# Last block of a mixer and expert kernel: where TensorE's bias products, one wait and the second tile's turns stand

## The edit

1. The two bias steps of PE are split and moved: `rel` is turned after va0, and `f` is made in the middle of va1, behind its fourth k.
2. The wait for all copies, which stood ahead of the loop, is cut: only the older tiles are waited for there. The wait for vb1, qT0, qT1, kT0 and kT1 stands behind the lead of step 0, and this lead has two chunks of za0 in place of one (the front of step 0 has one fewer).
3. `turn_y(1)` stands between out0 and out1, not between out1 and out2.

No instruction of another engine is changed, and none is added or removed on PE.

```diff
-    lead = front + (1 if h < S_HEADS else 0)
+    lead = front + (2 if h == 0 else 1 if h < S_HEADS else 0)
...
-                pe.wait_ge(loaded_second, 4 * 16)
-                pe.wait_ge(rel_ready, 1)
-                dst = open_bank("rel")
-                done(pe.transpose(dst[0:33, 0:S_HEADS], s_rel[0:S_HEADS, :], ident[0:S_HEADS, 0:S_HEADS]), "rel")
-                copied(pe, plan, "rel")
-                dst = open_bank("f")
-                done(pe.matmul(dst[0:S_HEADS, 0:384], s_relT[0:33, :], buckets[0:33, :], start=True, stop=True), "f")
-                for u in ("va", "vb"):
-                    for t in range(NT):
-                        token_tile(u, t)
+                def bias_rows():
+                    pe.wait_ge(loaded_second, 4 * 16)
+                    pe.wait_ge(rel_ready, 1)
+                    dst = open_bank("rel")
+                    done(pe.transpose(dst[0:33, 0:S_HEADS], s_rel[0:S_HEADS, :], ident[0:S_HEADS, 0:S_HEADS]), "rel")
+
+                def bias_table():
+                    copied(pe, plan, "rel")
+                    dst = open_bank("f")
+                    done(pe.matmul(dst[0:S_HEADS, 0:384], s_relT[0:33, :], buckets[0:33, :], start=True, stop=True), "f")
+
+                token_tile("va", 0)
+                bias_rows()
+                token_tile("va", 1, k1=4)
+                bias_table()
+                token_tile("va", 1, k0=4)
+                for t in range(NT):
+                    token_tile("vb", t)
...
-                copied(pe, plan, "qbA", "qbB", "kbA", "kbB", "va0", "va1", "vb0", "vb1", "qT0", "qT1", "kT0", "kT1")
+                copied(pe, plan, "qbA", "qbB", "kbA", "kbB", "va0", "va1", "vb0")
...
                     chunks(lead)
+                    if h == 0:
+                        copied(pe, plan, "vb1", "qT0", "qT1", "kT0", "kT1")
                     if h < S_HEADS:
                         first_stage(h)
...
                 for t in range(NT):
-                    if t:
-                        turn_y(t)
                     copied(pe, plan, f"yT{2 * t}", f"yT{2 * t + 1}")
                     for n in range(2):
+                        if (t, n) == (0, 1):
+                            turn_y(1)
                         dst = open_bank(f"out{2 * t + n}")
```

## What the kernel has to compute

```python
h = rms_norm_2(x, norm_w)
qa, ka, va, za, qb, kb, vb, zb, gl_a, gl_b = jnp.split(h @ w_in, SPLIT_POINTS, axis=-1)
qa, ka = rms_norm_2(split_heads(qa, 8), q_norm_w), rms_norm_2(split_heads(ka, 8), k_norm_w)
oa = moba_attention(qa, ka, split_heads(va, 8), rel_bias)      # softmax(q k / 8 + bias of the distance)
ob = stick_breaking_attention(split_heads(qb, 8), split_heads(kb, 8), split_heads(vb, 8))
ya = (merge_heads(oa) * silu(za)) @ w_up_moba
yb = (merge_heads(ob) * silu(zb)) @ w_up_sb
x = x + (sigmoid(gl_a + gb[:D]) * ya + sigmoid(gl_b + gb[D:]) * yb) @ w_out
```

## The kernel as it stood

| | us |
|---|---|
| median of 3 runs | 1051.71 |
| lowest, highest | 1049.93, 1052.14 |
| the profiled execution's own time | 1053.72 |
| its span, first to last instruction | 1051.5 |
| PE busy in it | 1031.5 (98%) |
| DVE, ACT, POOL busy | 397.2, 279.3, 97.9 |

### Profiler output for the unedited kernel

The page is one execution under the profiler, slowest core; times in us unless marked ns, Lnnn a source line. Parts: engine busy times, 40 slices in busy tenths (PEclk is TensorE's granted clock), DMA queues, the critical chain, the costliest instruction groups (busy, mean ns, idle before and its releaser), DMA issues.

```text
span 1051.5 us, 12900 instructions
## 1 busy us (share of the span) xinstructions
PE 1031.5 (98%) x4599; PEld 535.9 (51%) x4599; DVE 397.2 (38%) x970; ACT 279.3 (27%) x540; POOL 97.9 (9%) x144
## 2 busy tenths in 40 slices
PE   8999999999999999999999999999999999999998
PEld 4787654333333434777654333333334756855443
DVE  2362343443344441452343444344431221445221
ACT  4355331111111113354341111111112004565200
POOL 1320221000000002210220000000000200000000
PEclk9999999999999999999999999999999999999999
DMA  8646258999999997245258999999979626842000
GB/s 294 223 147 253 80 200 307 411 411 413 412 411 411 414 368 241 74 176 225 81 201 324 412 411 413 413 411 412 414 300 368 253 29 148 324 161 80 0 1 40
DMA packets 95325, 280.44 MB, mean 267 GB/s; under 512 B 15957, under 2 KB 29699, under 8 KB 86960
## 3 DMA queue, kind: packets, MB, share of 16 engines
q1 hardware_dynamic: 90208, 273.27, 68.5%
q0 software_dynamic: 5072, 6.56, 1.8%
HBM read 286.99 MB, written 4.72 MB: 277 GB/s over the span
## 4 chain that ended last, share of the span: by engine, by line
PE 88%; SPq 7%; DMA 2%; ACT 1%; issue 1%; DVE 1%; DVEq 0%; ACTq 0%
PE bank L935 17%; PE bank L1523 11%; PE bank L964 9%; PE bank L1051 9%; PE bank L886 6%; SPq L598 5%; PE bank L1254 5%; PE bank L1066 4%; PE bank L875 3%; PE bank L1501 3%; PE bank L1672 3%; PE bank L1541 3%; PE bank L1657 3%; DMA ring<-in_w 2%; SPq L604 1%
## 5 line engine op out<-in xcount | busy, mean ns | idle before, releaser
L935 PE MATMUL bank<-ring,arena 128*64 128x512 f32 x1024 | 228.5, 596 | 1.5 <-DMA ring<-in_w 1.5
L935 PEld LDWEIGHTS bank<-ring,arena 128*64 128x64 f32 x1024 | 71.1, 137 | 132.8 <-issue 124.1
L964 PE MATMUL bank<-ring,arena 128*64 128x512 f32 x512 | 116.9, 598 | 0.0
L1523 PE MATMUL bank<-ring,xfT 128*128 128x512 f32 x256 | 113.4, 596 | 0.0
L1051 PE MATMUL bank<-ring,xfT 128*128 128x384 f32 (+2 forms) x256 | 96.1, 526 | 2.5 <-DMA ring<-in_w_in 2.5
L886 PE MATMUL bank<-arena 128*128 128x512 bf16 x384 | 93.3, 379 | 0.0
L1694 ACT ACTIVATE arena<-bank 128x512 bf16<-128x512 f32 (+1 forms) x64 | 38.2, 597 | 190.4 <-PE bank L964 190.4
L2025 DVE TENSOR_TENSOR arena<-bank,arena 128x512 f32<-128x512 f32 x60 | 41.5, 691 | 119.4 <-ACT arena L1694 119.4
L1523 PEld LDWEIGHTS bank<-ring,xfT 128*128 128x128 f32 x256 | 47.4, 190 | 55.5 <-issue 55.0
L964 PEld LDWEIGHTS bank<-ring,arena 128*64 128x64 f32 x512 | 33.9, 136 | 68.4 <-issue 68.4
L1051 PEld LDWEIGHTS bank<-ring,xfT 128*128 128x128 f32 x256 | 47.7, 192 | 40.0 <-issue 26.6
(11 more groups left out here) (383 smaller groups left out, 1161.6 us busy)
## 6 DMA issues: line engine op xcount, KB each, us to landing
ring<-in_w SPq DMA_DIRECT2D x256, 512.0 KB
ring<-in_w SPq DMA_DIRECT2D x64, 1024.0 KB, 12.7
ring<-in_w_in SPq DMA_DIRECT2D x14, 2048.0 KB, 19.8
ring<-in_w_in SPq DMA_DIRECT2D x8, 1536.0 KB, 13.9
ring<-in_w_out SPq DMA_DIRECT2D x6, 2048.0 KB
x_store<-x POOLq DMA_DIRECT2D x4, 512.0 KB, 6.1
ring<-in_w_up_moba SPq DMA_DIRECT2D x1, 2048.0 KB
ring<-in_w_up_sb SPq DMA_DIRECT2D x1, 2048.0 KB
```

Of the source, the lines that this page charges most:

```text
L935: ins = pe.matmul(bank[5][CELL * e:CELL * (e + 1), :], xg[:, par, 4 * h + k, at:at + CELL], view[:, e, :, k, :], start=(h == 0 and k == 0) ...
L964: ins = pe.matmul(bank[5 + n][CELL * e:CELL * (e + 1), :], turned[:, par, c, CELL * e:CELL * (e + 1)], down_view(s)[:, e, c, n * HALF:(n + ...
L1523: ins = pe.matmul(dst[:, :], xfT[:, k, t * P:(t + 1) * P], w[:, k, :], start=(k == 0), stop=(k == KD - 1))
```

## On the chip

Change in run time: +0.60%.

The changed kernel takes 1057.46 us (median of 4 runs, 1056.45 to 1058.29) against 1051.62 before: a ratio of 1.0060, with an interval of 1.0048 to 1.0073. It is slower by 5.8 us. The profiled execution has a span of 1056.0 us and a time of 1058.29.

A forecast was written before the change was run, and what follows sets the result against it. PE, busy for 98% of the span, was taken as the bound. A stall with clock fall, +4.92, less 0.95 for the turns gave +3.97 us, so 1055.7 against the median 1051.71; range 1053.0 to 1058.0.

The forecast's parts named there:

- the likeliest case: Late f makes PE idle 6.0 us ahead of r0 and the clock falls: +3.97 us, 1055.7; chance 0.45.
- The bias chain: f, SP's write to skew, its read back, then DVE's first logits: all 9.0 us later.
- B: The moment at which s_bias is there, at DVE's first logits: 889.60 before, forecast 898.60.
- The stall: PE idle ahead of r0 in the last block, waiting on the late s_bias: 6.0 us.
- The turns of pT0: Behind r0 on PE: they wait for head 0's probabilities and start at 902.96, not 899.25.
- the forecast for that case: Same stall ahead of r0 with the clock kept: first_stage(2) 4.27 us later, sum +3.3 us, 1055.0; chance 0.25.
- The savings: PE's last block: bias steps split 1.33 us, wait behind two chunks 1.45, second tile's turns ahead of out1 0.95.
- the clock: TensorE's clock falls at the stall ahead of r0: 1.46 us, up to 0.5 vanishing; first_stage(2) 4.92 later, not 4.27.
- rival (b): Stall costs more: second low clock stretch of 1.46 us, or DVE, ACT or ga0 late: 1057.2 or more; chance 0.10.
- What was costed at nothing: DVE's normalising of q and k, and ring loads of ga0 and later, both behind late f: nothing.
- The bank of z2: z2 takes r0's bank, free at B + 8.8 = 907.40, so first_stage(2) starts then and not at 906.84.
- (d): s_bias doesn't bind PE at L1608 if at most 2.5 us later: only gains, -3.7 us, 1048.0; chance 0.08.

The follow-up runs named there:

- experiment 7: The changed kernel with only 64 of the 128 rows of skew written, leaving part of the bias wrong: 1047.56 us against 1051.09, ratio 0.9964.
- experiment 8: The kernel before, PE untouched, with SP writing 32 rows of skew once more ahead of the whole write: 1057.83 us against 1051.09, ratio 1.0059.
- experiment 3: The changed kernel plus 24 matmuls of zeros ahead of r0, where PE stood still: 1054.61 us against 1050.96 for the kernel before, ratio 1.0036.
- experiment 2: The changed kernel with the bias steps put back ahead of va0, keeping the wait and turns parts: 1048.40 us against 1050.96, ratio 0.9974.
- experiment 4: The changed kernel with the bias steps earlier instead: rel behind qb, f within kb: 1048.32 us against 1050.96 for the kernel before, ratio 0.9973.
- experiment 6: The changed kernel with rel behind va0's second k and f behind its fourth: 1047.93 us against 1051.09 for the kernel before, ratio 0.9969.
- experiment 1: The kernel before with only the bias steps moved, behind va0 and half of va1: 1057.01 us against 1050.96, ratio 1.0050.
- experiment 5: The changed kernel with rel behind va0's fourth k and f behind its eighth: 1053.29 us against 1051.09 for the kernel before, ratio 1.0025.

## Looking back

### Why the prediction was right, and where it was off

**Direction and mechanism: right.** The range of 1053.0 to 1058.0 held the time with 0.5 us to spare at its upper end; the likeliest value, 1055.7, was 1.8 us short. The mechanism is that of the likeliest case: `f` late, write to skew late, PE idle at r0, clock down. Experiments 7 and 8 show the link from both sides, 3 the clock.

**The bias chain.** Forecast: `f` 9.0 us later and B 9.0 us later. Measured from the block's start: `f` 68.31 against 59.03, 9.3 later. The streams of matmuls that a small step now cuts take longer to the next start than their count says: 16 took 6.96 us (847.94 to 854.90) where the forecast had 6.89, and 8 took 3.63 (855.02 to 858.65) where it had 3.45. B came 9.86 later, with 5.89 us from the read's issue in place of 5.33. The other runs with the same read gave 5.2 to 5.6, so that part differs from run to run; what sets it isn't shown.

**The stall.** Forecast 6.0 us, measured 6.60. The turns of pT0 had no wait of their own, because r0 took 1.84 us at the low clock. Without the fall (experiment 3) first_stage(2) came at 906.14 - 790.61 = 115.53, 4.25 us later than the 111.28 of before; the forecast for that case was 4.27. That these agree to 0.02 us is luck: B was 9.20 us late there and not 9.0, and from B to first_stage(2) were 8.58 us and not 8.8.

**The savings.** Forecast 1.33, 1.45 and 0.95. The 16 transposes to the first chunk now take 1.75 us in place of 3.19, saving 1.44; the turns 0.88 in place of 1.82, saving 0.94. The bias steps saved 1.02 (the transposes of q and k start at 86.32 in place of 87.34), a quarter less than forecast, again the cut streams. Experiment 2 measured 2.53 for the two, 4 and 6 3.56 for all. That both savings ahead of the stall are lost in it was right: experiment 1, without one of them, stalls 1.97 us less, 0.46 of it from its earlier s_bias, and its block is no shorter.

**The term that was mis-sized most: the clock.** The text gave its fall a price of 1.46 us from one row, of which up to 0.5 would vanish, and took 0.65 us net (4.92 in place of 4.27). Measured: 2.85 us, of which 0.68 vanish (experiment 3), 2.17 net. The row that it came from was a fall after 2.60 us of idle time, at 0.52 for 3.4 us. In a stall of 6.6 us the clock was down before work began, and 5.67 us of work still ran at the low level.

The sum was short by 2.11 us (3.97 forecast, 6.08 measured in the profiled block). The clock is 2.17 - 0.65 = 1.52 of it. The late B is 9.86 - 9.0 = 0.86, of which 0.56 are the longer read back. Against these, the way from B to first_stage(2) at full clock was 0.22 shorter than forecast (8.58 in place of 8.8), and what lies behind it gave 0.05 more. The forecast had a second low stretch in rival (b), at 1057.2, with a chance of 0.10; the result, 1057.46, is nearest to that. The only row there was showed the price after a short stall, and the one ahead was more than twice as long: that should have raised this chance.

**What was costed at nothing** was nothing: no wait on the ring loads of ga0 and later units, none on DVE's normalising of q and k. The bank of z2 had 0.56 us in the forecast without a fall (907.40 in place of 906.84). With the clock down it didn't bind, since r0's bank was free at 906.47, where L2702 of DVE ends, ahead of first_stage(2) at 908.70; at full clock (experiment 3) first_stage(2) started 0.06 us behind it. The rival by which the change is faster (d) named B of 2.5 us late as its point; experiment 6, with B 2.4 us late, had no stall, and 5, with 5.9 us late, had one of 2.69.

### What to carry over

On a kernel that is bound by one engine, an idle time of that engine isn't always waste: ask what the instruction ahead of the idle time starts elsewhere, and follow that chain to where the engine meets it again. Here 1.0 us was saved ahead of a transfer of 31.9 us with room for a delay of about 2.5 us, and the room is what limits the move: with four k of va0 ahead of `f` the block is 3.6 us shorter than before, with eight 1.0 us longer (2.2 by the runs), with va0's eight and four of va1 6.1 us longer. A stall on TensorE has its own price and then that of the clock behind it: here half of the 5.67 us that were worked at the low level, less the 0.68 us that the same stretch took longer than before at full clock too.

### What the runs showed of the hardware

- The granted clock fell to 0.50 within or just behind idle times of 2.60 us (before), 2.69 (experiment 5), 2.91 (8), 4.63 (1) and 6.60 (the change). After the three short ones it was low for about 3.4 us, all of it at work; after 6.60 us for 10.3 us, of which 5.67 at work, and after 4.63 us for 6.8 us (898.8 to 905.6 reads 0.50), 5.35 of it at work.
- The length of the idle time alone doesn't tell whether the clock falls. Besides the 2.53 us of the earlier trace rows, it stayed at 1.00 behind 2.72 us in the profile of the changed kernel and behind 2.84 us in that of experiment 7; it fell behind 2.09 us in that of experiment 8. In that of experiment 2 it fell at 542.6, where PE had been busy for 3.32 of the 4.0 us ahead, with transposes and products of 36 columns, and had no idle time over 0.5 us. What decides isn't shown. PE's row and a window of the changed kernel, the same of experiment 7 and of experiment 8, and two windows of experiment 2:

```profile
399.00 1.97 PE L1008 MATMUL bank<-consts,x 128*128 128x128 f32 x16 [2.72 <-issue]
399.00:404.00 5.00, 5.00 (x25) 3.51 (x26) 1.29 (x2) 4.21 (x12) 0.75 (x2) 1.00 0.25 40
400.17 1.97 PE L1011 MATMUL bank<-consts,x 128*128 128x128 f32 x16 [2.84 <-issue]
400.20:405.00 4.80, 4.80 (x24) 3.32 (x25) 1.29 (x2) 4.05 (x11) 0.75 (x2) 1.00 0.22 28
399.41 2.95 PE L1012 MATMUL bank<-consts,x 128*128 128x128 f32 x16 [2.09 <-issue]
400.20:403.60 3.40, 3.40 (x14) 2.66 (x13) 1.38 (x2) 3.31 (x11) 0.19 (x1) 0.50 0.09 14
538.50:542.50 4.00, 3.32 (x26) 2.77 (x25) 2.59 (x11) 4.00 (x8) 2.00 (x4) 1.00 1.01 300
542.60:546.00 3.40, 3.40 (x19) 1.48 (x18) 2.06 (x11) 0.29 (x2) 0.25 (x1) 0.50 1.02 383
```

- 24 matmuls of zeros in bf16 in the place of the stall of 6.6 us kept the clock at 1.00 (experiment 3), although their operands were all zero.
- The write to skew took 31.9 us from its issue to the read's issue in every kernel with the whole of it, beside kb's products (experiment 4) as beside the value tiles, and 16.6 us at half its rows (861.42 to 877.97). Two reads of 64 rows took 7.5 us together where one of 128 took 5.2 to 5.9.
